# A hybrid diffusion layer: five places where small VectorE and ScalarE steps change their order, and one output tile its bank

**Trace summary.** How to read it: one execution, slowest core, us unless ns; L and a number is a source line. 1 busy time by engine, 2 the same in 40 slices (tenths; PEclk the granted TensorE clock), 3 DMA queues, 4 the chain that set the end, 5 groups by cost and what they waited for, 6 DMA issues and landing times.

```text
span 1315.1 us, 25980 instructions
## 1 busy us (share of the span) xinstructions
PE 1294.9 (98%) x9834; PEld 1220.3 (93%) x9834; DVE 971.0 (74%) x2230; ACT 700.5 (53%) x1578; POOL 171.1 (13%) x161
## 2 busy tenths in 40 slices
PE   6999999999999999999999999999999999999998
PEld 4898999999999999999988889999999999999998
DVE  6677867777685867767447666767999698987995
ACT  4564736465464646555366654437564355534643
POOL 1002020202002020200202220000103300041022
PEclk7999999999999999999999999999999999999999
DMA  9743534334143333315425225522323323233223
GB/s 313 238 129 96 163 103 118 109 101 117 48 136 101 114 103 96 98 53 149 145 72 191 67 77 167 159 61 57 87 75 97 91 70 97 65 97 97 76 61 105
DMA packets 207860, 144.59 MB, mean 110 GB/s; under 512 B 9471, under 2 KB 197159, under 8 KB 207607
## 3 DMA queue, kind: packets, MB, share of 16 engines
q1 hardware_dynamic: 207447, 142.79, 37.0%
q10 hardware_dynamic: 288, 0.13, 0.0%
HBM read 126.73 MB, written 17.99 MB: 110 GB/s over the span
## 4 chain that ended last, share of the span: by engine, by line
PE 93%; DVE 3%; DMA 1%; issue 1%; ACT 1%; SPq 1%; DVEq 0%; ACTq 0%
PE ps L1304 33%; PE ps L1927 26%; PE ps L1671 7%; PE ps L1586 3%; PE ps L1907 2%; PE ps L1278 2%; PE ps L1526 2%; PE ps L1593 2%; PE ps L1409 1%; PE ps L1605 1%; PE ps L1780 1%; PE ps L1766 1%; PE ps L1812 1%; PE ps L1886 1%; PE ps L1604 1%; PE ps L1664 1%
## 5 line engine op out<-in xcount | busy, mean ns | idle before, releaser
L1304 PE MATMUL ps<-hT_r,WAH_r 128*128 128x320 f32 x624 | 155.1, 330 | 0.0
L1304 PE MATMUL ps<-xT_r,WAH_r 128*128 128x320 f32 x624 | 142.5, 310 | 0.0
L1927 PE MATMUL ps<-d_part_r,W_r 128*128 128x320 f32 x660 | 136.8, 310 | 1.1 <-DVE xT L3365 0.7
L1304 PE MATMUL ps<-hT_r,W_r 128*128 128x320 f32 x592 | 134.7, 311 | 0.0
L1927 PEld LDWEIGHTS ps<-d_part_r,W_r 128*128 128x128 f32 x660 | 107.5, 188 | 2.2 <-DVE xT L3365 1.5
L1304 PEld LDWEIGHTS ps<-hT_r,WAH_r 128*128 128x128 f32 x624 | 100.9, 190 | 9.2 <-issue 8.2
L1927 PE MATMUL ps<-t_big_r,W_r 128*128 128x320 f32 x380 | 107.5, 310 | 0.9 <-DVE c L3341 0.7
L1304 PEld LDWEIGHTS ps<-xT_r,WAH_r 128*128 128x128 f32 x624 | 105.1, 189 | 0.0
L1927 PE MATMUL ps<-b_part,W_r 128*128 128x320 f32 x456 | 101.2, 309 | 0.0
L1304 PEld LDWEIGHTS ps<-hT_r,W_r 128*128 128x128 f32 x592 | 99.5, 190 | 0.1
L1927 PE MATMUL ps<-t_small_r,W_r 128*128 128x320 f32 x304 | 93.9, 309 | 0.0
(11 more groups left out here) (483 smaller groups left out, 3447.6 us busy)
## 6 DMA issues: line engine op xcount, KB each, us to landing
oT<-in_ffn_w SPq DMA_DIRECT2D x44, 512.0 KB, 5.1
W<-in_w_in SPq DMA_DIRECT2D x36, 512.0 KB, 4.7
WAH<-in_w_ada SPq DMA_DIRECT2D x16, 1024.0 KB, 7.3
naT<-in_w_in SPq DMA_DIRECT2D x24, 512.0 KB, 4.2
ext_dram<-naT SPq DMA_DIRECT2D x28, 320.0 KB, 4.1
oT<-in_ffn_w SPq DMA_DIRECT2D x32, 256.0 KB, 4.0
tA<-ext_dram SPq DMA_DIRECT2D x16, 320.0 KB, 4.1
GCB<-gc_dram SPq DMA_DIRECT2D x7, 640.0 KB, 4.6
```

The source lines that it names most:

```text
L1304: m = e.matmul(ps[:, bank + b, 0:n], w[:, k, :], x[:, k, a:a + n], start=k == 0 and i == 0, stop=k == KD - 1 and i == 2, skip_group_check= ...
L1927: m = e.matmul(ps[:, bank, 0:HT], w[i][:, k, :], x[i][:, k, :], start=start and k == 0 and j == 0, stop=k == half - 1 and j == 2, skip_gro ...
```

**Timings so far.**

| what | value |
|---|---|
| median time | 1314.75 us |
| the profiled execution | 1316.9 us |
| its span | 1315.1 us |
| TensorE products (PE) | 1294.9 us busy, 98% |
| TensorE weight loads (PEld) | 1220.3 us busy, 93% |
| VectorE (DVE) | 971.0 us busy, 74% |
| ScalarE (ACT) | 700.5 us busy, 53% |
| GpSimd (POOL) | 171.1 us busy, 13% |
| mean granted TensorE clock | 0.993 |
| chain of waits: share of TensorE | 93% |

**Task.**

```python
def rmsnorm(x, g):
    xf = x.astype(jnp.float32)
    y = xf * lax.rsqrt(jnp.mean(xf * xf, axis=-1, keepdims=True) + RMS_EPS)
    return (y * g.astype(jnp.float32)).astype(x.dtype)
...
def na_qkv(u, qn_g, kn_g):
    ...
    q = rmsnorm(u[:, :, 0], qn_g) * NA_HD ** -0.5
    k = rmsnorm(u[:, :, 1], kn_g)
    return q, k, u[:, :, 2]
...
def merge(o_dn, o_na, gt, w_pa, w_pb, w_out):
    g_a, g_b = jnp.split(jax.nn.sigmoid(gt), 2, axis=-1)
    return (g_a * (o_dn @ w_pa) + g_b * (o_na @ w_pb)) @ w_out

def swiglu(h, w1, w3, w2):
    return (jax.nn.silu(h @ w1) * (h @ w3)) @ w2
...
    # neighbourhood attention: softmax(q k + bias) v over a clamped window and the context keys
    xs = xs + g1[:, None] * merge(o_dn, o_na, gt, w_pa[i], w_pb[i], w_out[i])
    xs = xs + g2[:, None] * swiglu(modulate(xs, norm2_g[i], sh2, sc2), ffn_w1[i], ffn_w3[i], ffn_w2[i])
```

**Change tried.** The logarithm of k moves between the two copies of P. At the pair of heads numbered 13, the small part of a w_pa weight is made ahead of the steps for the next group and not behind them. The output projection takes its banks from a list that begins with bank 4, no longer waits for the last but one gating step, has a wait for an eviction at tile 2, and the small part of its second weight is made behind the loop. In up turn 5 the small parts B21 and B22 of turn 1 come behind C22. In the first down turn of each round S4 comes ahead of y12a, and y22a ahead of A22.

```diff
--- before.py
+++ after.py
@@ -216,7 +216,8 @@
 PE_FIRST = {1: "sums k", 2: "turn v", 3: "turn c", 4: "turn k"}
 PE_SECOND = {0: "sums q", 1: "sums c"}
 ACT_FIRST = {0: ("sq",), 1: ("ln q",), 2: ("ln c",)}
-ACT_SECOND = {1: ("ln k",), 2: ("1/rms",)}
+ACT_BETWEEN = {1: ("ln k",)}
+ACT_SECOND = {2: ("1/rms",)}
 DVE_NEXT = {2: ("v rows",), 3: ("c rows", "qz", "kn"), 4: ("k out",)}
 
 
@@ -250,7 +251,9 @@
         names += [f"exp {2 * j}", f"exp {2 * j + 1}"] if j < PAIRS_OF_HEADS else []
         names += [f"out {j - 2}"] if j >= 2 else []
         names += named(ACT_FIRST, j)
-        names += [f"PT {2 * j - 2}", f"PT {2 * j - 1}"] if j else []
+        names += [f"PT {2 * j - 2}"] if j else []
+        names += named(ACT_BETWEEN, j)
+        names += [f"PT {2 * j - 1}"] if j else []
         names += named(ACT_SECOND, j)
     return names + [f"out {PAIRS_OF_HEADS - 1}"]
 
@@ -335,7 +338,8 @@
 AT_LAST = {3: ("B11 0", "D1 0"), 4: ("B21 1", "B22 1"), 5: ("D2 1", "D3 1", "D4 1")}
 AT_MIDDLE = {3: ("sum D1 0",)}
 AT_HIDDEN = {4: ("sum D2 1", "sum D3 1", "sum D4 1")}
-AT_FIRST = {4: ("B11 0", "D1 0"), 5: ("B21 1", "B22 1"), 6: ("D2 1", "D3 1", "D4 1")}
+AT_FIRST = {4: ("B11 0", "D1 0"), 6: ("D2 1", "D3 1", "D4 1")}
+BEHIND_C22 = {5: ("B21 1", "B22 1")}
 
 
 C22_SOON = (4, 6)
@@ -386,7 +390,7 @@
         if TURNS[n][0] == "up":
             sums = [f"sum S1 {n + 1}", f"sum S2 {n + 1}"]
             ahead = [*sums, *late] if n == FIRST else [*late, *AT_FIRST.get(n, ()), *sums]
-            sums_done = [f"C22 {n}", f"C11 {n}", w["S1"]] if n in C22_SOON else [f"C11 {n}", w["S1"], f"C22 {n}"]
+            sums_done = [f"C22 {n}", f"C11 {n}", w["S1"]] if n in C22_SOON else [f"C11 {n}", w["S1"], f"C22 {n}", *BEHIND_C22.get(n, ())]
             names += [*soon, w["A11"], *ahead, *sums_done, f"sum S3 {n + 1}", w["A12"], *AT_MIDDLE.get(n, ()), f"C12 {n}", f"sum S4 {n + 1}", f"hid1 {n}"]
             if even(n):
                 names += [w["S2"], f"hid {n}", f"sum D1 {n}", *AT_HIDDEN.get(n, ()), w["S3"], w["S4"], w["A22"]]
@@ -400,7 +404,7 @@
             continue
         if TURNS[n][1][1] == 0:
             u = n - 1
-            names += [f"S2 {n}", f"y11a {n}", f"D2 {u}", f"sum D4 {u}", f"B21 {u}", f"S3 {n}", f"D3 {u}", f"y12a {n}", f"y22b {n}", f"S4 {n}", f"B22 {u}", f"A22 {n}", f"D4 {u}", f"y22a {n}", f"y11b {n}"]
+            names += [f"S2 {n}", f"y11a {n}", f"D2 {u}", f"sum D4 {u}", f"B21 {u}", f"S3 {n}", f"D3 {u}", f"S4 {n}", f"y12a {n}", f"y22b {n}", f"B22 {u}", f"y22a {n}", f"A22 {n}", f"D4 {u}", f"y11b {n}"]
             names += [w["A11"], w["S1"], f"y12b {n}", w["A12"], w["S2"], w["S3"], f"y21 {n}"]
             continue
         usual = (("y11a", "A11"), ("y22b", None), ("y12a", "S1"), ("y11b", "A12"), ("y22a", None), ("y12b", "S2"), (None, "S3"), ("y21", "S4"), (None, "A22"))
@@ -864,6 +868,7 @@
 
         PLAIN = {"A11": (0, 0), "A12": (0, 1), "A21": (1, 0), "A22": (1, 1)}
         UP_BANKS = ((0, 4), (2, 6), (4, 0))
+        WO_BANKS = (4, 2, 4, 0, 2, 4, 0, 2)
         TURN_BANKS = (0, 4)
         PB_BANKS = (0, 2, 6)
 
@@ -1855,15 +1860,16 @@
                     m = pb_block(n, k)
                 m.then_inc(pb_mm, 1)
 
-            e.wait_ge(y_sum, 2 * KD - 3)
             for n in range(KD):
                 e.wait_ge(wo_lo, n + 1)
-                if n >= 3:
+                if n == 2:
+                    e.wait_ge(wo_x, 1)
+                elif n >= 3:
                     e.wait_ge(wo_x, n - 2)
                 for k in range(KD):
                     if n == 0:
                         e.wait_ge(y_lo, k + 1)
-                    m = three(2 * (n % 3), wo_big[:, n % 4, :, :], wo_small[n % 4], y_big, y_small, k, KD)
+                    m = three(WO_BANKS[n], wo_big[:, n % 4, :, :], wo_small[n % 4], y_big, y_small, k, KD)
                 m.then_inc(wo_mm, 1)
             def sums_of_squares(k):
 
@@ -2439,6 +2445,8 @@
                 for_next_pair(ACT_FIRST, j)
                 if j:
                     copy_P(2 * j - 2)
+                for_next_pair(ACT_BETWEEN, j)
+                if j:
                     copy_P(2 * j - 1)
                 for_next_pair(ACT_SECOND, j)
                 if j in PA_HI:
@@ -3168,8 +3176,10 @@
                         o_small(k)
                 if j == PAIRS_OF_HEADS:
                     pa_evict(PA_OUT[j])
+                if j in PA_LO and j % NT == 3:
+                    pa_lo_of(PA_LO[j])
                 for_next_pair(DVE_NEXT, j)
-                if j in PA_LO:
+                if j in PA_LO and j % NT != 3:
                     pa_lo_of(PA_LO[j])
                 if j in NA_LO:
                     na_lo_of(NA_LO[j])
@@ -3203,10 +3213,11 @@
                 e.tensor_tensor(ysum[:, i, :], yB[:, i, :], hT[:, n, :], ALU.add).then_inc(y_sum, 1)
                 if 0 < n < KD - 3:
                     pb_lo_of(n + 3)
-                if n in (5, 6):
-                    wo_lo_of(n - 5)
+                if n == 5:
+                    wo_lo_of(0)
                 e.wait_ge(y_hi, n + 1)
                 e.tensor_tensor(y_small[:, n, :], ysum[:, i, :], y_big[:, n, :], ALU.subtract).then_inc(y_lo, 1)
+            wo_lo_of(1)
             wo_lo_of(2)
 
             def wait(steps, name):
@@ -3250,7 +3261,7 @@
             for n in range(KD):
                 e.wait_ge(wo_mm, n + 1)
                 for b, a, w, c in PIECES:
-                    m = e.scalar_tensor_tensor(xT[:, n, a:a + w], ps[:, 2 * (n % 3) + b, a - b * HT:a - b * HT + w], mods[:, 16 + n, c:c + 1], xT[:, n, a:a + w], ALU.mult, ALU.add)
+                    m = e.scalar_tensor_tensor(xT[:, n, a:a + w], ps[:, WO_BANKS[n] + b, a - b * HT:a - b * HT + w], mods[:, 16 + n, c:c + 1], xT[:, n, a:a + w], ALU.mult, ALU.add)
                 m.then_inc(wo_x, 1)
                 if 1 <= n < KD - 1:
                     e.wait_ge(sq2_done, n + 1)
@@ -3418,6 +3429,9 @@
                     sum_small(n + 1, "S1")
                     if n not in C22_SOON:
                         sum_up("C22", n)
+                    for name in BEHIND_C22.get(n, ()):
+                        d, u = name.split()
+                        hid_small(int(u), d)
                     weight_sum(n + 1, "S3")
                     plain_small(n + 1, "A12")
                     for name in AT_MIDDLE.get(n, ()):
@@ -3456,13 +3470,13 @@
                     hid_small(n - 1, "B21")
                     sum_small(n, "S3")
                     hid_small(n - 1, "D3")
+                    sum_small(n, "S4")
                     result(n, "y12a")
                     result(n, "y22b")
-                    sum_small(n, "S4")
                     hid_small(n - 1, "B22")
+                    result(n, "y22a")
                     plain_small(n, "A22")
                     hid_small(n - 1, "D4")
-                    result(n, "y22a")
                     result(n, "y11b")
                     plain_small(n + 1, "A11")
                     sum_small(n + 1, "S1")
```

**Forecast.** The prediction took TensorE to bound the kernel, busy 1294.9 of 1315.1 us, so only its waits could be won: 0.8 + 0.6 + 0.3 + 0.7 + 0.5 = 2.9 us, to 1311.9 us, between 1310.3 and 1313.8 us.

**Effect.** Run time stayed within half a per cent, up by 0.18%.

The kernel became slower: 1317.17 us median (1316.04 to 1319.11 us, 13 runs) against 1315.12 us (1312.97 to 1317.41 us, 13 runs) for the kernel before, run beside it; the ratio is 1.0018, with a 95% interval of 1.0010 to 1.0026. That is 2.05 us more, where the forecast had been 2.9 us less.

What follows compares the result with a forecast made beforehand.

Steps and rivals of the forecast that it cites:

- The down turns: Last down turn: of the 0.3 us wait for B22 and 0.7 us for y22a, half counted as won, 0.5 us.
- y22a ahead of A22: Last down turn: y22a runs sooner, but A22 and D4 feed the same product, so half is counted, 0.5 us.
- The rival: Reordered down turns: two small parts in each meet GpSimd, 4.8 us lost against 2.4 us won, 1317.2 us; slower 0.05.
- the logarithm: Attention: ScalarE's logarithm of k runs before the second copy of P, so the sums start at once, 0.8 us.
- the weight part: Attention: the small part fits VectorE's idle time before the context rows' copy, so the row minimum comes sooner, 0.6 us.
- The output tile in bank 4: Output projection: the first tile writes a bank the last products do not use, so needs no eviction, 0.3 us.
- B21 and B22 behind C22: Up turn 5: two small parts of 0.4 us each step behind C22, and TensorE's whole wait goes, 0.7 us.
- what stands behind keeps its absolute time: Up turn 5: the steps behind the moved small parts come no later, with about 1 us in hand.
- The sum of the four parts outside the down turns: Attention, output projection and up turn 5: 0.8, 0.6, 0.3 and 0.7 us, 2.4 us won.

**Why the prediction was wrong.**

The prediction was 1311.9 us (1310.3 to 1313.8 us), from five gains that sum to 2.9 us; the kernel took 1317.17 us against 1315.12 us before. The main cause is the new order in the first down turn of each round: S4 ran beside a weight sum of GpSimd and delayed y12a, and y22a ahead of A22 made A22 and D4 late. With that order alone put back the kernel took 1312.56 us, 0.9982 (0.9973 to 0.9991) of the kernel before, and the stretch from the first down turn to the end, 318.5 us with the whole change, was 313.5 us again (313.3 us before).

- *The down turns, counted as a gain of 0.5 us.* This is the step that failed: the stretch grew by 5.2 us. I looked at the last of the three turns alone, since only there had TensorE waited (0.3 and 0.7 us), and took it that S4's small part would now run before GpSimd's weight sums. In the turns of rounds one and two it ran into them: 1.78 us for 0.68 us, ahead of y12a, for which TensorE then waited 1.0 us in each. With the sums held back until behind y22b, S4 took 0.69 us and that wait was gone, so it is the overlap that lengthens it. With y22a alone moved back behind D4 the stretch still took 315.7 us, 2.2 us more than with both steps back. In the last turn, the one that I had looked at, S4 did take 0.55 us for 1.26 us, but beside GpSimd's first sum and not ahead of it, and TensorE's waits there became 1.6 us for 1.0 us.
- *y22a ahead of A22.* I saw that A22 and D4 feed the same product as y22a and cut the gain to half for it, but not that the move leaves VectorE idle: y22a can't start before its product ends. VectorE stood still 1.13 us in round one, then made A22, now beside GpSimd's third sum (1.30 us for 0.68 us), and D4, and TensorE waited 0.7 us for D4 in rounds one and two and 1.6 us in the last. With S4 alone moved back behind y22b it waited 0.7 us for D4 in rounds one and two and not at all for D4 in the last; the stretch took 315.5 us, 2.0 us more than with both steps back.
- *The rival named the place and the time.* "Two small parts in each of the three turns meet GpSimd, 0.8 us more each" gave 1317.2 us. Its mechanism was right in part. Two small parts did newly meet GpSimd in rounds one and two, S4 (1.1 us longer) and A22 (0.6 us longer), and in the last turn D4 did (1.27 us for 0.48 us). Not in it were VectorE's standing still ahead of y22a and what that does to D4. That its price gives the measured time to 0.1 us is luck: it set 4.8 us of loss against 2.4 us won from 1314.75 us, where the stretches show 5.2 us against 2.0 us and the kernel before took 1315.12 us beside it. I gave slower over 0.2% a chance of 0.05, too little for a reordering whose effect in two of its three turns I had not looked up.
- *Attention: the logarithm (0.8 us) and the weight part (0.6 us).* Right, and the waits are gone. From the first w_pa product to the first output tile TensorE took 133.9 us for 136.4 us, 2.5 us less, with the bank's 0.3 us in it, where the listed waits are 1.7 us. TensorE's idle time there fell from 1.78 to 0.02 us; the other 0.7 us are in its busy time, 134.6 us before and 133.9 us after for the same 1058 products. A gap costs more than its listed length. The output projection's first pair of products began 0.80 us behind the pair ahead of it (829.96 and 830.76 us) for the usual 0.29 us, with 0.35 us listed, since products overlap; and the twelve small products of the sums of squares, three of them behind a gap, took 300 ns on average before and 274 ns after.
- *The output tile in bank 4 (0.3 us).* No eviction is waited for at its start any more, but the gain was given back inside the tile: from its first product to up turn 3 TensorE took 101.4 us for 100.8 us. Its last block needs the last small part of y, which left VectorE only at 831.31 us, and the product started at 831.36 us, when the pair before it had started at 830.79 us (0.57 us for the usual 0.29 us); the pair at 832.49 us, which came 0.16 us late, had waited for the second weight's small part, which the change makes later. With 0.10 us more behind each, that is the 0.6 us. The chain of waits, after, shows what sets that moment, the gating chain through VectorE and ScalarE:

```profile
828.84 0.84 DVE ysum L3213
...
829.70 0.75 ACT y_big L2474
...
830.47 0.84 DVE y_small L3219
...
831.36 2.71 PE ps L1676 x15
```

- *B21 and B22 behind C22 (0.7 us).* The wait went and the time did not: up turns 3 to 7 took 63.7 us for 63.8 us. What failed is that the whole wait was counted as won. Other steps kept their time, and TensorE, which now came to them sooner, waited for them instead. The first is a copy out of PSUM by ScalarE:

```profile
968.07 0.42 PE L1933 MATMUL ps<-t_big_r,W_r 128*128 128x320 f32 x1 [0.34 <-ACT naT L2552]
```

The second is C22 of turn 6: the product behind it started at 975.51 us, 0.45 us behind the one before it for the usual 0.15 us. The claim that what stands behind keeps its absolute time was right (counted from the first product of up turn 3, the copy began at 41.3 us and this C22 at 48.7 us, before at 41.4 and 48.8 us), and VectorE has nothing to give there: it is busy 24.3 of the 25 us from 955 to 980 us. From C22 of turn 5 to C22 of turn 6 it took 12.61 us before (967.76 to 980.37 us) and 13.33 us after (961.65 to 974.98 us), longer by 0.72 us, about the two parts that moved in between (0.8 us). No run put this part of the change back alone, but the stretch took 63.7 or 63.8 us in all five kernels that have it.
- *The sum of the four parts outside the down turns.* They were priced at 2.4 us, and with the down turns put back the kernel won 2.2 us. That this nearly fits is luck: 2.5 us came from attention and the tile's start, priced at 1.7 us, 0.6 us went again inside the output projection, and C22's 0.7 us brought 0.1 us.

**What to carry to other kernels.**

A step moved ahead of another on an engine meets new neighbours: before moving it, look up in every turn that shares the order, not only in the one with the wait, what GpSimd does at that moment and whether the step moved ahead must itself wait for TensorE. Steps that read PSUM are the ones to put beside GpSimd's sums, and steps with both inputs in SBUF the ones to keep off them. Where an engine is full over a stretch, a wait that is taken from one turn comes back in the next, and so it does where the steps that come later keep their time: look up how long before its use each of them is ready. A gap in a stream of products that overlap costs more than its listed length.

**What the runs showed of the hardware.**

GpSimd's sums stretch VectorE's steps that read two operands from SBUF (0.68 to 1.78 us for 128x512, 0.48 to 1.58 us for 128x320), and not those that read PSUM (four pieces, 1.25 us either way). With the sums held back, the same two steps took 0.69 and 0.49 us. In the first down turn of round one S4 ended at 997.57 us, 0.54 us behind the end of GpSimd's sum at 997.03 us; D3 ended 0.34 us and A22 0.55 us behind theirs. Each is 0.13 or 0.14 us less than the step takes alone. So the steps look as if they stood until the sum was over and then ran at full speed, and not as if they ran slower; this is read from the times and not seen directly. The Trainium skill, page "SBUF — State Buffer", section "Who interferes with whom", says this: a VectorE instruction with two inputs in SBUF contends with a GpSimd instruction that reads SBUF, and one with at most one such input does not, outside VectorE's two-port modes; the trace agrees.

It works the other way round as well. In the last round GpSimd's first sum (128x384; sums of this size that nothing held up took 1.00 to 1.04 us) took longer among VectorE's two-operand steps, and longest where S4 stood in its time. In the changed kernel with S4 alone moved back behind y22b:

```profile
1266.61 2.19 POOL L3611 TENSOR_TENSOR oT<-oT 128x384 f32<-128x384 f32 x1 [77.11 <-PE ps L1933]
```

With the whole change:

```profile
1268.97 2.66 POOL L3611 TENSOR_TENSOR oT<-oT 128x384 f32<-128x384 f32 x1 [77.11 <-PE ps L1933]
```

There S4 took its plain 0.55 us and GpSimd's sum 0.47 us more. What followed moved too. Counted from the start of the first sum, the third began 0.18 us later (4.19 for 4.01 us), and A22 beside it took 1.00 us for 0.78 us. The fourth, which waits for TensorE, began 0.50 us sooner (5.41 for 5.91 us), and D4, which with S4 moved back had ended just ahead of it, started 0.15 us behind it and took 1.27 us for 0.48 us. The last round is also where the two reorderings do not add up: TensorE's listed waits there are 1.0 us with both put back, 1.0 us with y22a alone put back, 0.7 us with S4 alone put back and 1.6 us with the whole change. Measured alone the two cost nothing there, together 0.6 us, which is about the difference between the 5.0 us that they cost together and the 4.2 us of the two when each is measured alone.
